# Gate blocks of the input projection in three float32r passes, with the convolution's transposes and the loads around them moved

## The chip, the cores and the metric

One core of one Trainium2 chip runs the whole block in one launch. The metric is device microseconds of that core for one execution; lower is better. The number given for a kernel is the median of its runs.

## The reference

The reference is one decoder block for 256 tokens of width 1024, all in float32. What matters here:

```python
xn = rmsnorm(h)
q, k, v, f_logit, conv_in, g_attn, g_conv = split(xn @ w_in)     # one projection
A = fox_attention(q, k, v, log_sigmoid(f_logit + b_forget)) @ w_attn_out
z = a * sigmoid(gate)                                            # conv_in = [a | gate]
C = silu(layernorm(causal_depthwise_conv31(z) + conv_b)) @ w_conv_out
h = h + (sigmoid(g_attn) * A + sigmoid(g_conv) * C) @ w_o
h = h + moe(rmsnorm(h))            # 32 experts, top 4 per token, clamped SwiGLU
h = h + sigmoid(rmsnorm(h) @ w_ple_gate) * (p @ w_ple_proj)
out = rmsnorm(h)
```

The attention has 8 heads of 64 and works in blocks of 128 queries. Each expert has a gate, an up and a down matrix of 1024 x 1024, so that all the experts' weights are 32 x 12 MB.

## The kernel before, in words

Every engine has its own program, written out by hand; semaphores with names order them. Within an engine the instructions run in the order in which they are written.

**Front.** The input projection is done in 18 column blocks of 256 columns (`BLOCKS`): four for the convolution's input, six for q, k and v (together 0 to 9, `FIRST_GATE` is 10), and eight for the gates `ga` and `gc` (10 to 17). The sync engine (SP) loads each block as 1 MB into one of eight slots of `ring_low`; block n waits until block n-8 has been multiplied (`block_done`). `project(n)` multiplies a block on TensorE and puts the result into bank 0 or 1, and ScalarE reads it out (`read_out`).

Blocks 1 to 9 are multiplied in three passes of type float32r. For this, ScalarE rounds the block into `w_parts_r` (`high_part`, L1006; four slots), VectorE subtracts that from the block to get the rest (`low_part`, L120), and TensorE adds up high x high, high x low and low x high. The block 0 and the gate blocks are multiplied directly as float32, straight from the slot, with neither ScalarE nor VectorE ahead of them.

**Attention units.** On TensorE the eight gate blocks are interleaved with the eight attention units: in iteration u come `project(10+u)`, the scores of unit u+1, the transposes of unit u's probabilities, and the product of unit u-1 with v. VectorE does in each iteration the softmax of unit u (maximum, then after ScalarE's exponentials the reciprocal and the scaling) and then a share of the convolution's taps: 124 instructions `convolve` (L1273) in all, of which 72 stand ahead of the units and 11 in each unit. TensorE turns the convolution to tokens (`conv_to_tokens`, L735) after unit 5; VectorE takes the layer norm's statistics and applies it (`ln_stats`, `ln_apply`, L1355 to L1368); TensorE turns it back (`conv_to_channels`, L743) ahead of the last `attend`. VectorE and ScalarE then do the swish (L1380, L1071, L1384), which ends in `silu_ready`.

**Branches and mixing.** `branch` (L772) multiplies by `w_attn_out` (branch A) and then by `w_conv_out` (branch C), 14 us each. VectorE multiplies both with the sigmoids of the gates and adds them (L1391 to L1398, `merge`), with the splitting of the experts' biases between the merges; `project_out` (L792) multiplies by `w_o`. Then come norm, router and the first expert (gather L300, products L333 and L354).

**Experts.** The weights of an expert come in six chunks of 2 MB (0 and 1 gate, 2 and 3 up, 4 and 5 down) into six places of one ring; the chunk of the next expert waits for `chunk_used`, which TensorE counts up after the last product with the one before it. Some 6 MB of gate weights of experts 13, 14 and 16 are loaded early into places that the front has left (`places_free`, L535).

**Places that share memory.** `w_parts_r` lies where `w_o` and later the experts' activations lie (`wide`). The split inputs `x_parts_r` lie where chunk 5 goes. Slots 2 and 3 of `ring_low` later hold `w_attn_out`, slots 4 and 5 `w_conv_out`; chunk 3 goes to slots 6 and 7, chunk 0 to slots 0 and 1. The biases of the experts (`bias_in`) go where the convolution was.

**The order of SP's loads before:** blocks, `w_o` (once block 9 is done), `w_attn_out`, `w_conv_out`, chunks 4 and 5, then after the last block chunks 3 and 0, after `silu_ready` the biases, after branch A `p` and chunk 1, after branch C `b_down` and chunk 2, and then the early gate weights.

Of the kernel before, what the change touches and what calls it, by code (L numbers as in the profile page):

```python
# [23 lines left out]
P = 128  # L24
# [7 lines left out]
def build_block(nc, x, p, norm_mix, w_in, b_forget, w_attn_out, conv_w, conv_b, conv_ln_g, conv_ln_b,  # L32
                w_conv_out, w_o, norm_ffn, w_router, b_router, w_gate, b_gate, w_up, b_up,
                w_down, b_down, norm_ple, w_ple_gate, w_ple_proj, norm_final, out):
    _, T, D = x.shape
# [7 lines left out]
    NT, KD, KA, KP = T // P, D // P, AW // P, PLE // P  # L43
# [7 lines left out]
    FRONT = 8  # L51
# [13 lines left out]
    FIRST_GATE = len(BLOCKS)  # L65
# [6 lines left out]
    with ExitStack() as ctx:  # L72
# [395 lines left out]
        def _(sp):  # L468
# [26 lines left out]
            def load_first(c):  # L495
                rows = mats[c // PER_MAT][0, 0, (c % PER_MAT) * ROWS:(c % PER_MAT + 1) * ROWS, :]
                sp.dma_start(ring_slot(c), rows.rearrange("(p k) n -> p (k n)", p=P)).then_inc(chunk_dma[c], 16)

            for n in range(FRONT, NB):
                load_block(n)  # L500
            sp.wait_ge(s["block_done"], FIRST_GATE)
            for half in range(2):
                rows = slice(half * 4, half * 4 + 4)
                sp.dma_start(w_o_sb[:, rows, :], w_o[0].rearrange("(k p) n -> p k n", p=P)[:, rows, :]
                             ).then_inc(wo_dma, 16)
            for slot, src, got in ((AO_SLOT, w_attn_out, ao_dma), (CO_SLOT, w_conv_out, co_dma)):
                sp.wait_ge(s["block_done"], FRONT + slot + 2)
                sp.dma_start(ring_low[:, slot:slot + 2, :].rearrange("p s (k n) -> p (s k) n", n=D),
                             src[0].rearrange("(k p) n -> p k n", p=P)).then_inc(got, 16)
            for c in (4, 5):  # L510
                load_first(c)
            sp.wait_ge(s["block_done"], NB)
            for c in (3, 0):
                load_first(c)
            sp.wait_ge(s["silu_ready"], 1)
            for part in range(3):
                for m, bias in enumerate((b_gate, b_up)):
                    sp.dma_start(bias_in[part * E:(part + 1) * E, m * D:(m + 1) * D], bias[0]).then_inc(bias_dma, 16)
            for c in [1, 2]:
                if c == AO_SLOT // 2:  # L520
                    sp.wait_ge(s["branch_a"], 1)
                    sp.dma_start(p_sb, p[0, 0].rearrange("(t p) d -> p t d", p=P)).then_inc(p_dma, 16)
                if c == CO_SLOT // 2:
                    sp.wait_ge(s["branch_c"], 4)
                    sp.dma_start(b_down_sb, b_down[0]).then_inc(bdown_dma, 16)
                load_first(c)
# [91 lines left out]
        def _(pe):  # L618
# [28 lines left out]
            def project(n):  # L647
# [6 lines left out]
                else:  # L654
                    pe.wait_ge(s["params_ready"], 1)
                if 0 < n < FIRST_GATE:
                    pe.wait_ge(s["x_low"], 2)
                    pe.wait_ge(s["w_low"], n)
                    w = [w_part(n, part) for part in range(2)]
                    rows = [x_parts_r[:, part] for part in range(2)]  # L660
                    products = [(0, 0), (0, 1), (1, 0)]
                else:
                    w, rows = [ring_low[:, n % FRONT, :].rearrange("p (k c) -> p k c", k=KD)], [hnT[:]]
                    products = [(0, 0)]
# [85 lines left out]
            for u in range(8):  # L750
                project(FIRST_GATE + u)
                if u < 7:
                    scores(u + 1, 0)
                turn_probs(u)
                if u < 7:
                    scores(u + 1, 1)
                if u >= 1:
                    attend(u - 1)
                if u == 5:
                    conv_to_tokens()  # L760
            conv_to_channels()
            attend(7)

            def branch(first_bank, mat, rows, got, ready, counts, done):

                for m in range(KD):
                    for k in range(KA):
                        if m == 0:
# [10 lines left out]

            branch(4, 0, attn_sb, ao_dma, "attn_ready", (2, 4, 6, 8), "branch_a")  # L780
            pe.wait_ge(s["block_out"], NB)
# [200 lines left out]
        def _(act):  # L982
# [50 lines left out]
            for n in range(FIRST_GATE):  # L1033
                read_out(n)
                if n and n + 4 < FIRST_GATE:
                    high_part(n + 4)
# [11 lines left out]
            for u in range(8):  # L1048
# [4 lines left out]
                for hh in range(2):  # L1053
                    nc.scalar.activation(probs[:, u % 2, hh, 0:nk], bank[4 + u % 2][:, hh * 256:hh * 256 + nk],
                                         ACT.Exp, bias=sm_stat[:, u % 2, 2 + hh:3 + hh], scale=SCALE,
                                         accum_out=sm_stat[:, u % 2, 4 + hh:5 + hh]).then_inc(s["probs_exp"], 1)
                read_out(FIRST_GATE + u)
                act.wait_ge(s["probs_turned"], u + 1)
                if u >= 2:
# [153 lines left out]
        def _(dve):  # L1213
# [115 lines left out]

            TAPS_FIRST, TAPS_UNIT = 72, 11  # L1330
            convolve(38, TAPS_FIRST - 38)

            def softmax(u):
                b, hp, qb = u % 2, u // 2, u % 2
# [6 lines left out]
                nc.vector.tensor_scalar(sm_stat[:, b, 2:4], sm_stat[:, b, 0:2], -SCALE, None,  # L1341
                                        ALU.mult).then_inc(s["row_max"], 1)
                dve.wait_ge(s["probs_exp"], 2 * u + 2)
                nc.vector.reciprocal(sm_stat[:, b, 0:2], sm_stat[:, b, 4:6]).then_inc(s["rows_recip"], 1)
# [26 lines left out]
            for u in range(8):  # L1371
                softmax(u)
                convolve(TAPS_FIRST + TAPS_UNIT * u, TAPS_UNIT)
                if u == 5:
                    ln_stats()
                if u == 6:
                    ln_apply()
            for m in range(4):
# [245 lines left out]
```

## Time and profile before

| | |
|---|---|
| median of 3 runs | 1178.15 us (1178.11 to 1178.45) |
| the profiled execution | 1179.59 us, of which the trace's span is 1177.8 us |
| TensorE busy | 1089.8 us (93% of the span) |
| VectorE, ScalarE busy | 289.8 us, 168.9 us |
| moved by the DMA engines | 439.87 MB, mean 373 GB/s |

A row of the stretches gives for each engine its busy time in that stretch with the number of instructions, then the granted clock of TensorE (1.00 is full speed), the mean busy share of the DMA engines and what they moved. A row of the chain gives start, duration and what ran; the chain is followed back from the last instruction. A row of the timeline gives start, duration, engine, line, operation, output and inputs with their shapes, and in brackets how long the engine was idle before it and who ended that.

### The profile page before, as it was taken

The numbers are of one execution on the slowest core, as the hardware profiler recorded it, in microseconds if no ns is written. First come the engines' busy times: TensorE is split into PE (matmuls) and PEld (weight loads), VectorE is DVE, ScalarE is ACT, GpSimd is POOL, SyncE is SP. The second block draws the span as 40 slices with busy tenths as digits, with TensorE's granted clock in tenths as the row PEclk, the third lists the DMA queues.
The fourth block names the chain that finished last, engine by engine and source line by source line (L and its number), as shares of the span: only waits on it lengthen the run. The fifth ranks groups of instructions, "written<-read, shape, count | busy, mean of one in ns | idle before, by whom it ended". The sixth has DMA issues, their size and how long they took to land.

```text
span 1177.8 us, 15592 instructions
## 1 busy us (share of the span) xinstructions
PE 1089.8 (93%) x6614; PEld 513.7 (44%) x6614; DVE 289.8 (25%) x585; ACT 168.9 (14%) x337; POOL 10.9 (1%) x35
## 2 busy tenths in 40 slices
PE   8999999899998888888899999999888888888797
PEld 6997785434333333333333333333333333333246
DVE  5986344511111111111111111111111111111037
ACT  5522221201000000000010011110000000000024
POOL 2000000000000000000000000000000000000000
PEclk8999999999999999999999999999999999999999
DMA  9774373699999999999999999999999999999970
GB/s 301 244 248 160 165 250 130 244 427 427 427 428 428 429 428 427 429 428 429 429 429 426 425 427 427 427 426 428 429 427 427 429 428 429 428 428 428 426 326 37
DMA packets 52831, 439.87 MB, mean 373 GB/s; under 512 B 5019, under 2 KB 23987, under 8 KB 27572
## 3 DMA queue, kind: packets, MB, share of 16 engines
q1 hardware_dynamic: 52500, 438.19, 89.8%
q10 hardware_dynamic: 288, 1.05, 0.3%
q8 instruction: 34, 0.56, 0.2%
q14 instruction: 9, 0.07, 0.0%
HBM read 438.17 MB, written 1.05 MB: 373 GB/s over the span
## 4 chain that ended last, share of the span: by engine, by line
PE 52%; DMA 44%; issue 1%; DVE 1%; ACT 1%; SPq 0%; POOL 0%; POOLq 0%; DVEq 0%
DMA ring_low<-in_w_up 44%; PE bank L333 20%; PE bank L671 10%; PE bank L354 7%; PE bank L772 2%; PE bank L792 2%; PE bank L364 2%; PE bank L300 2%; PE bank L953 1%; PE bank L702 1%; PE bank L829 1%; PE bank L341 1%; ACT wide L422 1%; DMA reg_c<-in_conv_w 1%; PE bank L319 1%
## 5 line engine op out<-in xcount | busy, mean ns | idle before, releaser
L333 PE MATMUL bank<-ring_low,wide 128*64 128x512 f32 x2000 | 451.2, 596 | 48.9 <-DMA ring_low<-in_w_up 43.6
L333 PEld LDWEIGHTS bank<-ring_low,wide 128*64 128x64 f32 x2000 | 139.8, 137 | 339.2 <-issue 239.4
L354 PE MATMUL bank<-ring_high,wide 128*64 128x512 f32 x1024 | 226.8, 595 | 21.3 <-ACT wide L422 21.3
L354 PEld LDWEIGHTS bank<-ring_high,wide 128*64 128x64 f32 x1024 | 70.7, 137 | 155.9 <-issue 127.9
L399 DVE TENSOR_SCALAR wide<-bank 128x512 f32<-128x512 f32 x32 | 22.1, 692 | 463.3 <-PE bank L333 463.3
L403 DVE TENSOR_SCALAR wide<-bank 128x512 f32<-128x512 f32 x32 | 22.1, 692 | 221.8 <-PE bank L333 221.8
L671 PE MATMUL bank<-hnT,ring_low 128*128 128x256 f32 x288 | 66.0, 388 | 0.8 <-DVE hnT L1228 0.8
L300 PEld LDWEIGHTS bank<-sel,wide 128*128 128x128 bf16 x1536 | 53.7, 118 | 24.9 <-issue 24.9
L364 PE MATMUL bank<-wide 64*128 64x512 f32 x256 | 63.9, 616 | 0.0
L416 ACT ACTIVATE wide<-bank 128x256 f32<-128x256 bf16 x32 | 12.3, 384 | 352.5 <-PE bank L310 352.5
L671 PEld LDWEIGHTS bank<-hnT,ring_low 128*128 128x128 f32 x288 | 55.2, 194 | 9.5 <-DVE hnT L1228 1.2
L300 PE MATMUL bank<-sel,wide 128*128 128x64 bf16 x1536 | 57.1, 198 | 0.9 <-DVE sel L387 0.9
L412 ACT ACTIVATE wide<-wide 128x512 f32<-128x512 f32 x32 | 20.2, 630 | 245.9 <-DVE wide L399 245.9
L427 ACT ACTIVATE wide<-bank,gate_slot 128x512 f32<-128x512 f32 x32 | 22.0, 688 | 226.5 <-PE bank L354 226.5
L1273 DVE SCALAR_TENSOR_TENSOR reg_d<-reg_d,params 128x256 f32<-128x256 f32 x120 | 48.5, 479 | 0.0
L394 DVE TENSOR_TENSOR wide<-bank,params 128x512 f32<-128x512 f32 x32 | 22.1, 692 | 75.4 <-PE bank L310 75.1
L671 PE MATMUL bank<-x_parts_r,w_parts_r 128*128 128x256 f32 x224 | 40.7, 284 | 0.0
L364 PEld LDWEIGHTS bank<-wide 64*128 64x128 f32 x256 | 21.9, 186 | 40.4 <-issue 39.8
L671 PEld LDWEIGHTS bank<-x_parts_r,w_parts_r 128*128 128x128 f32 x224 | 35.0, 192 | 0.5 <-issue 0.4
L671 PE MATMUL bank<-x_parts_r,ring_parts 128*128 128x256 f32 x112 | 31.7, 283 | 0.0
L319 PE MATMUL bank<-reg_a,hot 96*64 96x512 bf16 x128 | 25.6, 388 | 2.9 <-issue 2.9
L792 PE MATMUL bank<-wide,reg_e 128*128 128x512 f32 x64 | 28.0, 594 | 0.0
(233 smaller groups left out, 678.1 us busy)
## 6 DMA issues: line engine op xcount, KB each, us to landing
ring_high<-in_w_down SPq DMA_DIRECT2D x64, 2048.0 KB, 21.8
ring_low<-in_w_up SPq DMA_DIRECT2D x64, 2048.0 KB, 25.6
ring_low<-in_w_gate SPq DMA_DIRECT2D x61, 2048.0 KB, 24.4
ring_low<-in_w_in SPq DMA_DIRECT2D x18, 1024.0 KB, 8.4
wide<-in_w_o SPq DMA_DIRECT2D x2, 2048.0 KB, 13.1
ring_low<-in_w_ple_gate SPq DMA_DIRECT2D x4, 1024.0 KB, 17.0
ring_low<-in_w_attn_out SPq DMA_DIRECT2D x1, 2048.0 KB, 8.2
ring_low<-in_w_conv_out SPq DMA_DIRECT2D x1, 2048.0 KB, 8.9
```

Source lines behind the costliest of these rows:

```text
L300: last = nc.tensor.matmul(bank_x[:, k * SLOTS:(k + 1) * SLOTS], x_parts[:, t, part, features(k)], sel[:, b, t, 0, :], start=n == 0, stop=n ...
L319: nc.tensor.matmul(dst[n * 64:(n + 1) * 64, :], hot[:, b, :], bias3[:, which * D + n * HALF:which * D + (n + 1) * HALF], start=True, stop= ...
L333: last = nc.tensor.matmul(dst[n * 64:(n + 1) * 64, :], xT[:, GROUP * c + kk, :], at[:, col + n * HALF:col + (n + 1) * HALF], start=False, ...
L354: last = nc.tensor.matmul(bank_y[n * 64:(n + 1) * 64, :], hT[:, k % 4, (k // 4) * 64:(k // 4 + 1) * 64], ring_slot(slot)[:, kk * D + n * H ...
L364: last = nc.tensor.matmul(acc_bank[t][n][:, :], selT[n * 64:(n + 1) * 64, b, t * P:(t + 1) * P], y_sb[n * 64:(n + 1) * 64, :], start=first ...
L394: nc.vector.tensor_tensor(xT, bank_x[:, :].rearrange("p (k s) -> p k s", k=KD), bcast(g_ffn, SLOTS), ALU.mult).then_inc(s["xT_ready"], 1)
L399: nc.vector.tensor_scalar(g_clip, bank_g[:, :], SWIGLU_LIMIT, None, ALU.min).then_inc(s["gclip_ready"], 1)
L403: nc.vector.tensor_scalar(u_clip, bank_u[:, :], SWIGLU_LIMIT, -SWIGLU_LIMIT, ALU.min, ALU.max).then_inc(s["uclip"], 1)
L671: last = nc.tensor.matmul(dst[:, j * BLK:(j + 1) * BLK], a, b, start=k == 0 and q == 0, stop=k == KD - 1 and q == len(products) - 1)
L772: last = nc.tensor.matmul(bank[first_bank + m // 2][:, (m % 2) * T:(m % 2 + 1) * T], out_mat(mat)[:, k, m * P:(m + 1) * P], rows[:, k, :], ...
L792: last = nc.tensor.matmul(bank[4 + 2 * t + n][:, :], sig_a[:, k, t * P:(t + 1) * P], w_o_sb[:, k, n * HALF:(n + 1) * HALF], start=k == 0, ...
L1273: ins = nc.vector.scalar_tensor_tensor(out=conv[:, m, :], in0=z_pad[:, m, j:j + T], scalar=tap(j, m), in1=conv[:, m, :], op0=ALU.mult, op1 ...
```

## The change

All eight gate blocks are now multiplied in the same three float32r passes as blocks 1 to 9. So ScalarE makes eight more high parts (four behind the reads of blocks 6 to 9, four within the units behind the read of the block, ahead of the copy of the turned probabilities), and VectorE eight more low parts: that of block 10 ahead of the units, those of 11 to 17 inside units 0 to 6, between the maximum and the scaling of the softmax, which is cut into two functions for this. The convolution's taps are spread anew: 66 ahead of the units, 8 in each (2 remain for unit 7). The turn to tokens, the layer norm's statistics and its application come behind the last unit, and the turn back to channels sits in the middle of branch A (`halfway`).

On SP the loads go in another order: after the blocks come `w_attn_out`, `w_conv_out`, chunk 4, chunk 3 and, after the last block, `w_o` (its place now holds high parts until then). After `silu_ready` come the biases, and behind them chunk 5 (its place now holds the split inputs until the last block), chunk 0, `p` and chunk 1, `b_down` and chunk 2.

```diff
-            sp.wait_ge(s["block_done"], FIRST_GATE)
+            for slot, src, got in ((AO_SLOT, w_attn_out, ao_dma), (CO_SLOT, w_conv_out, co_dma)):
+                sp.wait_ge(s["block_done"], FRONT + slot + 2)
+                sp.dma_start(ring_low[:, slot:slot + 2, :].rearrange("p s (k n) -> p (s k) n", n=D),
+                             src[0].rearrange("(k p) n -> p k n", p=P)).then_inc(got, 16)
+            load_first(4)
+            sp.wait_ge(s["block_done"], FRONT + 2 * 3 + 2)
+            load_first(3)
+            sp.wait_ge(s["block_done"], NB)
             for half in range(2):
...
-            for c in (4, 5):
-                load_first(c)
-            sp.wait_ge(s["block_done"], NB)
-            for c in (3, 0):
-                load_first(c)
             sp.wait_ge(s["silu_ready"], 1)
...
-            for c in [1, 2]:
+            for c in (5, 0, 1, 2):
...
-                if 0 < n < FIRST_GATE:
+                if n:
                     pe.wait_ge(s["x_low"], 2)
                     pe.wait_ge(s["w_low"], n)
...
-                if u == 5:
-                    conv_to_tokens()
-            conv_to_channels()
+            conv_to_tokens()
             attend(7)
...
                 for m in range(KD):
+                    if m == KD // 2 and halfway:
+                        halfway()
...
-            branch(4, 0, attn_sb, ao_dma, "attn_ready", (2, 4, 6, 8), "branch_a")
+            branch(4, 0, attn_sb, ao_dma, "attn_ready", (2, 4, 6, 8), "branch_a", conv_to_channels)
...
-                if n and n + 4 < FIRST_GATE:
+                if n:
                     high_part(n + 4)
...
                 read_out(FIRST_GATE + u)
+                if FIRST_GATE + u + 4 < NB:
+                    high_part(FIRST_GATE + u + 4)
...
-            TAPS_FIRST, TAPS_UNIT = 72, 11
+            TAPS_FIRST, TAPS_UNIT = 66, 8
             convolve(38, TAPS_FIRST - 38)
-
-            def softmax(u):
+            low_part(dve, FIRST_GATE)
...
             for u in range(8):
-                softmax(u)
+                softmax_max(u)
+                if FIRST_GATE + 1 + u < NB:
+                    low_part(dve, FIRST_GATE + 1 + u)
+                softmax_scale(u)
                 convolve(TAPS_FIRST + TAPS_UNIT * u, TAPS_UNIT)
-                if u == 5:
-                    ln_stats()
-                if u == 6:
-                    ln_apply()
+            ln_stats()
+            ln_apply()
```

## Rows read from the trace of the kernel before

**Rows 1.** The page: shares of the chain that ended last, by engine

```profile
PE 52%; DMA 44%; issue 1%; DVE 1%; ACT 1%; SPq 0%; POOL 0%; POOLq 0%; DVEq 0%
```

**Rows 2.** Stretches: PE, PEld, DVE, ACT, POOL busy, clock, DMA share, GB/s

```profile
77.40:153.40 76.00, 76.00 (x403) 60.27 (x402) 37.15 (x105) 18.37 (x57) 0.71 (x1) 1.00 0.49 186
...
200.00:210.00 10.00, 10.00 (x43) 5.94 (x42) 5.45 (x13) 3.40 (x3) 0.00 (x0) 1.00 0.00 0
...
225.00:230.00 5.00, 5.00 (x26) 1.67 (x24) 0.99 (x7) 0.00 (x0) 0.00 (x0) 1.00 0.31 69
...
230.00:1098.00 868.00, 800.72 (x4988) 301.95 (x4984) 118.46 (x242) 77.75 (x190) 0.00 (x0) 1.00 1.01 428
```

**Rows 3.** The chain that ended last, in order of time: start, us, what

```profile
41.33 34.74 PE bank L671 x288
...
77.47 6.96 PE bank L671 x32
...
86.45 6.96 PE bank L671 x32
...
95.49 7.10 PE bank L671 x32
...
134.30 6.91 PE bank L671 x32
...
151.73 1.02 PE bank L743 x8
...
153.34 27.82 PE bank L772 x128
181.16 20.60 PE bank L792 x48
...
214.37 0.55 POOL stat L584
...
316.13 23.95 DMA ring_low<-in_w_up
```

**Rows 4.** Timeline of VectorE between the last q, k, v blocks and unit 1

```profile
55.50 2.29 DVE L120 TENSOR_TENSOR ring_parts<-ring_low,w_parts_r 128x2048 fp32r<-128x2048 f32 x1
...
75.08 3.25 DVE L1273 SCALAR_TENSOR_TENSOR reg_d<-reg_d,params 128x256 f32<-128x256 f32 x8
...
86.48 0.69 DVE L1337 TENSOR_REDUCE sm_stat<-bank 128x2 f32<-128x512 f32 x1 [1.58 <-PE bank L705]
...
88.67 0.62 DVE L1347 TENSOR_SCALAR reg_b<-reg_b,sm_stat 128x256 f32<-128x256 f32 x2
```

**Rows 5.** Timeline of ScalarE: a high part, a read of a gate block

```profile
53.57 1.90 ACT L1006 ACTIVATE w_parts_r<-ring_low 128x2048 fp32r<-128x2048 f32 x1
...
84.46 0.60 ACT L1031 ACTIVATE reg_e<-bank 128x512 f32<-128x512 f32 x1 [4.63 <-PE bank L671]
```

**Rows 6.** Timeline of VectorE from the layer norm to the last merge

```profile
133.90 1.30 DVE L1355 BATCH_NORM_STATS2 stat<-bank 128x6 f32<-128x512 f32 x2 [7.55 <-PE bank L735]
...
135.51 0.17 DVE L1361 TENSOR_SCALAR stat<-stat 128x2 f32<-128x2 f32 x1
...
143.34 1.53 DVE L1368 TENSOR_SCALAR reg_a<-bank,stat 128x512 f32<-128x512 f32 x2 [5.57 <-PE bank L705]
...
156.34 1.23 DVE L1384 TENSOR_TENSOR reg_a<-reg_d 128x1024 f32<-128x1024 f32 x1 [2.09 <-ACT reg_d L1071]
167.39 2.48 DVE L1391 TENSOR_TENSOR reg_e<-reg_e,bank 128x512 f32<-128x512 f32 x4 [9.82 <-PE bank L772]
...
183.12 0.69 DVE L1398 TENSOR_TENSOR reg_e<-reg_e 128x512 f32<-128x512 f32 x1
```

**Rows 7.** DMA issues: what, queue, count, KB each, median us to landing

```profile
wide<-in_w_o SPq DMA_DIRECT2D x2, 2048.0 KB, 13.1
...
reg_d<-in_b_gate SPq DMA_DIRECT2D x3, 128.0 KB, 7.4
...
reg_a<-in_b_down SPq DMA_DIRECT2D x1, 128.0 KB, 2.4
```

More of the change, by code:

```diff
@@ L505, in _ @@
                              ).then_inc(wo_dma, 16)
[L506 to L509, printed above, removed]
-            for c in (4, 5):
-                load_first(c)
-            sp.wait_ge(s["block_done"], NB)
-            for c in (3, 0):
-                load_first(c)
             sp.wait_ge(s["silu_ready"], 1)
@@ L758, in _, with branch @@
                     attend(u - 1)
-                if u == 5:
-                    conv_to_tokens()
-            conv_to_channels()
+            conv_to_tokens()
             attend(7)
-            def branch(first_bank, mat, rows, got, ready, counts, done):
+            def branch(first_bank, mat, rows, got, ready, counts, done, halfway=None):
                 for m in range(KD):
+                    if m == KD // 2 and halfway:
+                        halfway()
                     for k in range(KA):
@@ L1328, in _, with softmax_max @@
                                     ALU.subtract).then_inc(s["cum_parts"], 1)
-            TAPS_FIRST, TAPS_UNIT = 72, 11
+            TAPS_FIRST, TAPS_UNIT = 66, 8
             convolve(38, TAPS_FIRST - 38)
-            def softmax(u):
+            low_part(dve, FIRST_GATE)
+            def softmax_max(u):
                 b, hp, qb = u % 2, u // 2, u % 2
@@ L1342, in softmax, with softmax_scale @@
                                         ALU.mult).then_inc(s["row_max"], 1)
+            def softmax_scale(u):
+                b, qb = u % 2, u % 2
+                nk = (qb + 1) * P
                 dve.wait_ge(s["probs_exp"], 2 * u + 2)
```

## The prediction

> **What bounds the kernel now.** I read first the page's chain of waits by engine [rows 1]: 52% TensorE, 44% DMA, little else. So there are two regimes, and the next question is where each holds. The chain in order of time [rows 3] answers it: up to 316 us nearly every piece is TensorE's, after that long pieces of DMA follow. The stretches [rows 2] say the same from the other side. In the attention units (77.4 to 153.4) TensorE is busy for 76.00 of 76.00 us at clock 1.00, while the DMA engines are busy 0.49 of the time; from 230 to 1098 they are busy 1.01 at 428 GB/s, and the chain's long pieces there are theirs. What must be seen is the seam: from 200 to 210 the DMA engines move nothing, from 225 to 230 they are at 0.31. They are idle there because the next expert's chunks wait for the places that TensorE frees with its first expert. So the saturated stretch begins when TensorE gets there, not when earlier bytes are done. A microsecond off TensorE's front starts the long transfer a microsecond earlier.
>
> **The blocks on TensorE.** The eight gate blocks stand on the chain as two pieces of 6.96, five of 7.10 and one of 6.91 [rows 3]: 56.33 us. The same shape in three passes is on the chain too: 34.74 us for six blocks, 5.79 each [rows 3]. Eight of them are 46.32 us. Saving: 10.01 us. Both figures are at clock 1.00, with all the copies of the high and low parts running beside them, so I take them as they are.
>
> The ratio is 0.82, not 3/4. At three quarters the saving would be 56.33/4 = 14.1 us; but a pass in this form takes 34.74/288 = 120.6 ns, a quarter of a float32 product only 7.04/16/4 = 110 ns [rows 3]. The Trainium skill, FP8 and Floating Point Precision, section TensorE Precision Notes, counts four passes through the array for a true FP32 product; by that count alone dropping one saves the quarter, where the rows give 10.01. I keep the rows.
>
> **The first new wait.** `project(10)` now waits for the low part of block 10, and VectorE makes it behind 66 taps. Before, taps 64 to 71 run from 75.08 for 3.25 us [rows 4], 0.41 each. Two of them remain there, until 75.89; a low part takes 2.29 [rows 4], so it is ready at 78.2. TensorE would begin the block at 77.47 [rows 3]. The wait is 0.7 to 0.9 us with the signalling; I take 0.8. Queued behind it on TensorE is everything, so this is paid in full. The lower bound is 0, should VectorE come to its taps earlier; the upper one is 1.5, should it come later by about half of what it idled ahead of unit 1 (1.58).
>
> **Feeding the other seven.** ScalarE: a high part is 1.90, the read of a block 0.60 [rows 5]. The four made in the early blocks fall into idle time (a block lasts 5.79 there, read and high part take 2.50). The four in the units delay the copy of the turned probabilities and the next exponentials by 1.90 us each; queued behind are `attend`, a unit later, and VectorE's scaling. ScalarE works 18.37 us in these 76 [rows 2] and gets 7.6 more, so it keeps up.
>
> VectorE is tighter. In unit 1 it goes from the maximum (86.48) to the end of the scaling (88.67 + 0.62) in 2.81 us, part of which is waiting for the exponentials [rows 4]. Of these 2.81, the reduction is 0.69 and the scaling 0.62; the 1.5 between them are small steps and the wait. Now a low part of 2.29 goes in between, where it covers that waiting, and eight taps follow, 3.25: 2.81 + 2.29 + 3.25 = 8.35 us if nothing is covered, some 7.3 if about 1 of the 1.5 is (my estimate). TensorE's unit will be 5.79 plus what stands between blocks: 8.98 − 6.96 = 2.02 and 9.04 − 6.96 = 2.08 in the first two [rows 3], on average (153.34 − 77.47 − 56.33 − two turns of 1.02)/8 = 2.2 [rows 3], hence 8.0. So VectorE keeps up by 0.7 us a unit, or lacks 0.35 if nothing is covered. Besides, low part 11+u is wanted only at the end of block 10+u, over two microseconds after it can be done. I price the feed at 0, with 0 and 7 x 0.35 = 2.5 us as the bounds. Nothing is to be gained.
>
> **The layer norm behind the units.** The turn to tokens (1.02, as the turn back [rows 3]) just moves along TensorE. All 124 taps are through before it: VectorE has two taps left in the last unit, and its low parts are done. Then come statistics until 135.51 + 0.17 from 133.90, 1.78 us; the power on GpSimd, 0.55 as in its other use [rows 3]; the application, 1.53 [rows 6]: 3.9 us. What hides it is the last `attend` and half of branch A, 27.82/4 = 7.0 us [rows 3]. That leaves 3 us; were they gone, each further microsecond would be paid.
>
> After the turn back, VectorE and ScalarE need until 156.34 + 1.23 from 151.73, 5.8 us, to reach the end of the swish [rows 3, 6]. The cover is the turn itself (1.02) and the second half of branch A (7.0): 2 us to spare ahead of branch C. ScalarE's two sigmoids of the gates follow its part of the swish; if each takes what a copy of that size takes (1.90 [rows 5]), they end with branch A, within half a microsecond, and VectorE, which before idled 9.82 us for branch A alone [rows 6], then loses its head start. TensorE doesn't see that: `project_out` asks for the merges one after another, and its first six of eight parts take 20.60 (four pairs for one half of the tokens, two for the other [rows 3]), so it comes to the fourth pair at 181.16 + 3 x 3.43 = 191.5, while the last merge was done at 183.12 + 0.69 = 183.8 [rows 6]: 7.7 us to spare. Cost 0 as long as these hold, with 0 and 2 as the bounds (the whole of the two spare microseconds missed once more).
>
> **SP's order.** Every load moved past another one counts here. `w_o` (two of 2 MB, median 13.1 us [rows 7]) now starts with the last block done, at about 140 (78.2 + 7 x 8.0 + 5.8), and is wanted at the end of branch C, some 31 us later: hidden. The biases wait for `silu_ready` as before, at about 155. They were 7.4 us in landing behind two chunks; alone, a load of this size took 2.4 [rows 7]. VectorE wants them after its four products of branch A, at 2.5 us behind branch A (167.39 + 2.48 [rows 6]). With 2.4 they land just in time, with 7.4 some 4 us late, and both are within the 7.7 us that the last merge has to spare. Cost 0 at either end. Chunks 5, 0, 1 and 2 come behind: 8 MB, some 20 us at 428 GB/s, the last of them released by branch C as before. Branch C and `project_out` alone, 13.9 + 20.6 us [rows 3], lie between the swish and the first expert. Hidden. `w_attn_out`, `w_conv_out` and chunks 4 and 3 are wanted tens of microseconds later than they land.
>
> **The sum.** 10.0 − 0.8 = 9.2 us. The profiled execution took 1179.59, giving 1170.4; it lies 1.44 above the median of the runs, 1178.15. Against that median: **1169.0 us**.
>
> **Rivals.**
> - *The transfers hide it.* If the DMA engines already had a backlog when TensorE reaches the first expert, the 9.2 us would come back as waits for chunks, at the first long DMA piece of the chain (316 us): 1178. For it: 44% of the chain is DMA, and 8 MB of chunks now start later. The Trainium skill, Perfetto Trace Analysis, section Roofline, holds that a single core is bounded by its 16 DMA engines at about 435 GB/s; by that rule the long stretch, at 428, has nothing to give, and the trace agrees. Against it: 0 GB/s from 200 to 210 [rows 2], with nothing new placed there.
> - *The feed or the layer norm gives part back.* VectorE misses in most units, 2.5 us, or application or swish come late by 1 to 3 beyond their spare 3 and 2: 1170.5 to 1174. For it: the spare times are small against the steps they are worked out from. Against: each is positive.
> - *VectorE becomes the bound: slower.* Place: the wait of `project(11)` to `project(17)` for low parts. Each microsecond of its unit beyond 8.0 costs seven. At 9.3 all is lost; from 9.7 on the kernel is slower, at 10.0 by 7 x 2.0 − 9.2 = 4.8 us, 1183. For it: it is the engine that gets 18 us of low parts. Against: its sum of rows ends at 8.35.
> - *The full quarter.* The gate blocks come at three quarters of their time: 14.1 − 0.8 = 13.3, 1164.9. Against: the measured 5.79 of the same shape.
>
> **How the numbers follow.** Chances: forecast 0.74, its own range 1167 to 1171 (wait 0 to 1.5, feed up to 1); part given back 0.14; transfers hide it 0.06; VectorE the bound 0.03; the full quarter 0.03. The range of 8 in 10 takes the forecast and most of the part given back: 1166.8 to 1173. A measurement of this kernel tells 0.2%, 2.4 us, from no change. Faster: forecast, full quarter and nearly all of the part, 0.90; same 0.06; slower 0.04.
>
> **What would show it.** Right: gate blocks of 5.8 us; a single idle of TensorE of under 1 us ahead of block 10, none ahead of 11 to 17; branch A beginning near 143 and the first expert some 9 us earlier; the long DMA stretch as long as before. Wrong: TensorE idle in the units with VectorE's low part as releaser; TensorE waiting at the turn back for the application, or ahead of branch C for the swish; a merge waiting for the biases; a DMA piece on the chain ahead of the first expert, or more of them after it.

## The result: faster, by less than half of the forecast

| | before | after |
|---|---|---|
| median of 8 runs each, side by side | 1178.95 us (1178.11 to 1181.47) | 1174.87 us (1173.14 to 1176.40) |
| the profiled execution | 1179.59 us, span 1177.8 | 1174.52 us, span 1172.8 |

The ratio is 0.9963, with 95% between 0.9954 and 0.9971: 4.4 us faster, where 9.2 were forecast. The median of 1174.87 lies above the range of 1166.8 to 1173. In the two profiled executions it is 5.07 us.

### The profile page after: what moved, and what is told of

The parts are those of the page before. It is cut to its first block, busy times and chain, and to the rows that moved or that the text cites. A ratio compares the mean times of both kernels' runs of the same rounds, so it can differ in the third digit from the quotient of the medians.

```text
span 1172.8 us, 15880 instructions
## 1 busy us (share of the span) xinstructions
PE 1081.0 (92%) x6742; PEld 513.3 (44%) x6742; DVE 307.4 (26%) x593; ACT 182.6 (16%) x345; POOL 10.9 (1%) x35
## 4 chain that ended last, share of the span: by engine, by line
PE 49%; DMA 44%; DVE 3%; issue 2%; ACT 1%; SPq 0%; POOL 0%; POOLq 0%; DVEq 0%
DMA ring_low<-in_w_up 44%; PE bank L333 21%; PE bank L354 7%; PE bank L669 7%; PE bank L770 2%; PE bank L790 2%; PE bank L364 2%; PE bank L300 2%; DVE reg_d L1273 1%; PE bank L951 1%; PE bank L827 1%; PE bank L700 1%; PE bank L341 1%; DVE ring_parts L120 1%; ACT wide L422 1%
## 5 line engine op out<-in xcount | busy, mean ns | idle before, releaser
L333 PE MATMUL bank<-ring_low,wide 128*64 128x512 f32 x2000 | 451.2, 596 | 50.4 <-DMA ring_low<-in_w_up 42.7
L333 PEld LDWEIGHTS bank<-ring_low,wide 128*64 128x64 f32 x2000 | 140.0, 137 | 340.4 <-issue 243.2
L669 PE MATMUL bank<-x_parts_r,w_parts_r 128*128 128x256 f32 x480 | 87.8, 285 | 0.8 <-DVE ring_parts L120 0.8
L669 PEld LDWEIGHTS bank<-x_parts_r,w_parts_r 128*128 128x128 f32 x480 | 74.8, 192 | 2.5 <-issue 2.4
L669 PE MATMUL bank<-x_parts_r,ring_parts 128*128 128x256 f32 x240 | 67.9, 283 | 0.0
L669 PEld LDWEIGHTS bank<-x_parts_r,ring_parts 128*128 128x128 f32 x240 | 46.0, 192 | 0.0
L364 PEld LDWEIGHTS bank<-wide 64*128 64x128 f32 x256 | 21.9, 186 | 40.4 <-issue 39.8
L120 DVE TENSOR_TENSOR ring_parts<-ring_low,w_parts_r 128x2048 fp32r<-128x2048 f32 x17 | 38.7, 2286 | 2.1 <-ACT w_parts_r L1004 2.1
L1004 ACT ACTIVATE w_parts_r<-ring_low 128x2048 fp32r<-128x2048 f32 x17 | 32.3, 1905 | 1.7 <-DMA ring_low<-in_w_in 1.7
```

The costliest lines, as they stand in the source:

```text
L120: nc.vector.tensor_tensor(ring_parts[:, n % FRONT, :], ring_low[:, n % FRONT, :], w_parts_r[:, n % 4, :], ALU.subtract).then_inc(s["w_low" ...
L333: last = nc.tensor.matmul(dst[n * 64:(n + 1) * 64, :], xT[:, GROUP * c + kk, :], at[:, col + n * HALF:col + (n + 1) * HALF], start=False, ...
L364: last = nc.tensor.matmul(acc_bank[t][n][:, :], selT[n * 64:(n + 1) * 64, b, t * P:(t + 1) * P], y_sb[n * 64:(n + 1) * 64, :], start=first ...
L669: last = nc.tensor.matmul(dst[:, j * BLK:(j + 1) * BLK], a, b, start=k == 0 and q == 0, stop=k == KD - 1 and q == len(products) - 1)
L1004: nc.scalar.activation(w_parts_r[:, n % 4, :], ring_low[:, n % FRONT, :], ACT.Copy).then_inc(s["w_high"], 1)
```

## The profile after

**The front.** The chain that ended last, of the kernel after, in order of time (start, us, what); it answers to [rows 3]. `L669` are the products of the projection, `L733` and `L741` the turns, `L770` the branches, `L333` the experts' gate and up products.

```profile
42.82 5.96 PE bank L669 x48
...
77.44 2.21 DVE ring_parts L120
...
79.79 5.99 PE bank L669 x48
...
87.80 5.81 PE bank L669 x48
...
144.13 1.02 PE bank L733 x8
...
145.74 7.11 PE bank L770 x32
152.85 0.87 PE bank L741 x8
153.72 20.72 PE bank L770 x96
...
217.57 7.09 PE bank L333 x32
...
309.41 23.62 DMA ring_low<-in_w_up
```

Each gate block is now one piece of 48 passes. The eight are 5.99, 5.81, 5.95, 5.94, 5.95, 5.94, 5.95 and 5.94: 47.47 us where [rows 3] had 56.33. VectorE's low part stands on the chain ahead of the first of them, and the timeline of TensorE says how long that cost:

```profile
79.79 0.48 PE L669 MATMUL bank<-x_parts_r,w_parts_r 128*128 128x256 f32 x2 [0.83 <-DVE ring_parts L120]
```

0.83 us. After that no other engine stands on the chain until the turn back has run in the middle of branch A. The first expert begins 6.71 us earlier than before: at 217.57, where the chain of before has its first piece of that line at 224.28,

```profile
224.28 7.09 PE bank L333 x32
```

and the first long DMA piece 6.72 earlier (309.41 against 316.13 in [rows 3]). So what TensorE gains in the front does reach the long transfer, to a hundredth. The stretches answer to [rows 2]; the starts are moved along by those 6.71 us, the last end by 7.50:

```profile
193.29:203.29 10.00, 10.00 (x43) 5.94 (x42) 5.46 (x13) 3.40 (x3) 0.00 (x0) 1.00 0.00 0
...
223.29:1090.50 867.21, 800.70 (x4988) 302.01 (x4984) 118.64 (x242) 77.75 (x190) 0.00 (x0) 1.00 1.01 428
```

The pause of the DMA engines is still there, and the long stretch still runs at 428 GB/s.

Only 6.71 arrive, not 8.86 − 0.83 = 8.03, because block 4 began 1.49 us later in this execution (42.82, in [rows 3] 41.33), ahead of anything that the change touches. Counted from block 4 to the first expert it is 182.95 us before and 174.75 after: 8.20, the sum of 8.86 − 0.83 and of 0.17 in smaller pieces (the turn back takes 0.87 inside the branch where it took 1.02).

**The end.** This is the part that the prediction never looked at. The chain of the kernel before, from the last products in the loop over the experts to the gate and up products of the last expert, which stands behind the loop:

```profile
1103.56 7.09 PE bank L354 x32
1110.65 2.86 issue
...
1114.15 3.90 PE bank L333 x11
1118.06 1.67 issue
1119.73 11.98 PE bank L333 x53
```

and the same place in the kernel after:

```profile
1096.10 7.09 PE bank L354 x32
1103.19 3.09 issue
...
1106.68 1.72 PE bank L333 x7
1108.40 4.00 issue
1112.40 14.23 PE bank L333 x57
```

Behind the last product of the loop over the experts TensorE twice stands still with nothing to wait for that the profile shows ("issue"). The first stop is about the same. The second has grown from 1.67 to 4.00, and it comes after 7 products, not after 11. Of the 7.46 us that the loop ends earlier (1103.19 against 1110.65), the end gives 2.46 back: from the loop's last product to the end of the span it is 69.61 us, before 67.15.

Why there? At this point TensorE leaves the loop and takes one of two branches. The helper that every engine uses:

```python
def finish_passes(eng, body, last, tail, between=None, straight=None):
    ...
    with eng.If(n > SLOTS):
        last()
        with eng.Fori(0, E) as e:
            ...
        if between:
            between()
        tail()
    with eng.Else():
        ...
            last()
            tail()
```

The first branch is for an expert with more than 64 tokens (`SLOTS`). None has as many here, so the engine jumps over the whole first branch, a loop of all experts' products and a copy of the tail. The DMA engines show what it jumps into. The page lists a queue that carries instructions; before, and then after:

```profile
q8 instruction: 34, 0.56, 0.2%
```

```profile
q8 instruction: 35, 0.57, 0.2%
```

One piece more, some 16 KB of code; TensorE has 128 products more, with as many weight loads (6614 and 6742). In short windows each piece can be found by its packet, since a packet is counted where it starts. Before, in the windows 1110.8 to 1111.0 and 1116.6 to 1117.3 (packets, MB, share of 16 engines):

```profile
q8 instruction: 1, 0.02, 33.4%
...
q8 instruction: 1, 0.02, 9.5%
```

After, in the windows 1103.6 to 1103.8 and 1109.9 to 1110.2:

```profile
q8 instruction: 1, 0.02, 34.4%
...
q8 instruction: 1, 0.02, 22.9%
```

A packet takes 1.1 us of one engine (0.344 x 16 x 0.2, 0.229 x 16 x 0.3). In both kernels one starts 0.2 to 0.6 us after the loop's end, and TensorE goes on some 2.6 us after that; the next starts some 6 us after the first, and TensorE goes on 2.2 to 3.1 us after that. So the second piece of code is there about 9.1 us after the loop's end, whatever stands in the first (1119.73 − 1110.65 = 9.08; 1112.40 − 1103.19 = 9.21). What stands in the first piece is all that covers it: 11 products before, 7 after.

## The experiments

The first theory is this one, the far jump: the change has moved the last expert's code against the borders of the fetched pieces. The rival: the end is longer for a reason that belongs to the change itself (other loads, other memory, later buffers), and the place of the code has nothing to do with it. A second question goes with it: do the moves of the convolution and of the loads cost anything of their own?

| kernel | median, us | ratio to before (95%) | block 4 to first expert | loop's end to end of span |
|---|---|---|---|---|
| before | 1178.95 | | 182.95 | 67.15 |
| after | 1174.87 | 0.9963 (0.9954 to 0.9971) | 174.75 | 69.61 |
| a_fill8 | 1174.63 | 0.9960 (0.9947 to 0.9973) | 174.73 | 70.49 |
| a_fill16 | 1169.40 | 0.9918 (0.9904 to 0.9932) | 175.51 | 63.78 |
| b_fill4 | 1181.70 | 1.0017 (1.0008 to 1.0027) | 182.96 | 70.62 |
| b_fill20 | 1177.91 | 0.9983 (0.9973 to 0.9993) | 182.96 | 66.77 |
| a_moves | 1177.91 | 0.9973 (0.9962 to 0.9984) | 183.01 | 65.35 |
| a_taps63 | 1168.24 | 0.9897 (0.9882 to 0.9911) | 174.59 | 63.83 |
| a_swap | 1168.76 | 0.9896 (0.9880 to 0.9911) | 176.22 | 64.22 |
| b_swap | 1177.88 | 0.9980 (0.9971 to 0.9989) | 182.96 | 64.24 |
| best | 1168.73 | 0.9901 (0.9885 to 0.9918) | 174.51 | 64.41 |
| a_warm | 1168.65 | 0.9912 (0.9897 to 0.9927) | 174.72 | 63.80 |
| b_warm | 1176.11 | 0.9966 (0.9954 to 0.9978) | 182.96 | 64.84 |
| best_warm | 1165.64 | 0.9894 (0.9879 to 0.9910) | 173.92 | 64.36 |

The ratio is to the kernel before as it ran beside each group (its median there was between 1179.62 and 1180.22 for the experiments). The two columns on the right come from the chain of each profile. Kernels with `a` are made from the kernel after, with `b` from the kernel before.

**Filler in the branch that is never entered: a_fill8, a_fill16, b_fill4, b_fill20.** Nothing that runs is changed; TensorE's code behind that branch moves by so many products.

```diff
-            finish_passes(pe, further, last_one, tail)
+            finish_passes(pe, further, last_one, tail, lambda: pe_stay_warm(16))
```

> The changed kernel with 16 filler products (32 instructions) written into the branch of TensorE's program that is never entered, so that only the place of the code behind it shifts. In the profile of the changed kernel, TensorE waits 3.1 us at the entry of the last expert's straight code and 4.0 us again after 7 of its products, 9.2 us after the entry. Theory one (the second wait is the arrival of the next piece of instructions; only the products left in the first piece cover it): the entry now falls just behind the border of a piece, the second wait is gone, and the time drops by 3 to 4 us, to about 1171. Theory two (the missing 4 to 5 us of the forecast lie in the front: a later start and slower gate blocks): no change, about 1174.9, and the two waits stay.

> The changed kernel with 8 filler products (16 instructions) in the branch that is never entered. Theory one (arrival of instructions): the entry comes nearer to the border of the piece, fewer products stand ahead of the second wait (7 become none or few), and that wait grows from 4.0 to 5 or 6 us: 1 to 2 us slower than the changed kernel, 1176 to 1177. Theory two (the loss lies in the front): no change, 1174.9.

> The kernel before with 4 filler products (8 instructions) in the branch that is never entered: the number by which the last expert's products come nearer to the border, if the changed kernel's second wait stands after 7 products and that of the kernel before after 11. Theory one (arrival of instructions): second wait 1.7 becomes about 4 us, the kernel is about 2.4 us slower than before. Theory two (the loss lies in the front): same time as before.

> The kernel before with 20 filler products (40 instructions) in the branch that is never entered. Theory one (arrival of instructions): the entry falls behind the border, the second wait (1.67 us) is gone, 1.5 us faster than before. Theory two (the loss lies in the front): same time as before.

The chains behind the loop's end, in that order: a_fill16,

```profile
1101.62 2.93 issue
...
1104.96 3.46 PE bank L333 x16
...
1108.44 18.98 DMA ring_low<-in_w_ple_gate
```

a_fill8,

```profile
1103.30 2.81 issue
...
1106.52 5.49 issue
1112.01 8.57 PE bank L333 x32
```

b_fill4,

```profile
1109.17 2.85 issue
...
1112.43 1.72 PE bank L333 x7
1114.15 3.89 issue
1118.03 15.66 PE bank L333 x57
```

and b_fill20:

```profile
1111.22 3.42 issue
...
1115.29 9.48 PE bank L333 x24
```

The products between the two stops count the shift exactly: 11 in the kernel before, 7 with four fillers, and then the two stops are those of the kernel after, to a quarter of a microsecond; 7 in the kernel after, none with eight. With 16 and with 20 the second stop is gone: the border no longer falls among these products. The kernel before, with four products that never run, is slower by 0.17%; the kernel after, with 16 of them, faster than the kernel before by 0.82%. The rival falls: nothing but the place of code differs here.

In a_fill8 the stop of 5.49 in place of 4.00 left the median where it was, and the forecast of 1 to 2 us more missed; in the profile the end is 0.88 longer (70.49 against 69.61). There too the second piece of code is there at about the same time, 8.71 us after the loop's end (1112.01 − 1103.30): the longer stop only stands where the kernel after has its 7 products. b_fill20 shows another side of it. The stop is gone, and yet 24 products take 9.48 us, which at full clock take 5.2 (32 take 6.87 elsewhere). Its stretch from 1116 to 1120 (busy PE, clock, DMA share, GB/s):

```profile
1116.00:1120.00 4.00, 4.00 (x12) 0.50 1.00 418
```

Behind the stop of 3.42 us the clock was at 0.50, the lower of the two levels (1.2 GHz). In a_fill16, behind a stop of 2.93, it stayed at 1.00. So the end of b_fill20 is only 0.38 us shorter than that of the kernel before (66.77 against 67.15), and the median gained no more than 0.17%. The length of the stop doesn't decide it: behind 2.87 us in b_warm (further down) the clock was at 0.73 from 1116 to 1120, behind 3.07 in a_warm at 1.00.

**The moves without the passes: a_moves.** The gate blocks are float32 products again, and all else is as after (with 20 fillers, to take the second stop away).

```diff
-                if n:
+                if 0 < n < FIRST_GATE:
                     pe.wait_ge(s["x_low"], 2)
...
-                if n:
+                if n and n + 4 < FIRST_GATE:
                     high_part(n + 4)
...
-            low_part(dve, FIRST_GATE)
```

> The changed kernel with the gate blocks multiplied in float32 again (no high and low parts for blocks 10 to 17); the moved transposes and layer norm, the spread of the taps and the order of the loads stay as changed, and 20 filler products in the branch never entered put the last expert's code where it had no second wait in the kernel before. Theory one (the moves cost nothing, the passes make the whole front gain): as the kernel before with the same filler, about 1178, gate blocks of 6.9 to 7.1 us, no wait at the turn back or ahead of branch C. Theory two (the moves take part of the gain back): 1 to 3 us slower than that, with TensorE waiting there.

Its chain, from the first gate block to branch C:

```profile
78.77 6.96 PE bank L669 x32
...
152.21 1.02 PE bank L733 x8
...
153.82 7.10 PE bank L770 x32
160.93 0.87 PE bank L741 x8
161.80 20.72 PE bank L770 x96
```

Everything is on TensorE, and nothing is waited for. From the first gate block to branch A it is 75.05 us, and 75.92 with the turn back of 0.87 that now comes later; before it was 75.87 with the turn back inside (77.47 to 153.34 in [rows 3]). The moves of the convolution and of the loads cost nothing. The passes are what brings the time.

**The branches exchanged: a_swap, b_swap.** If the jump over the unused branch is what costs, the straight path should stand first.

```diff
-            with eng.If(n > SLOTS):
-                last()
-                ...
-            with eng.Else():
+            with eng.If(n < SLOTS + 1):
                 if straight:
                     straight()
                 else:
                     last()
                     tail()
+            with eng.Else():
+                last()
+                ...
```

> The changed kernel with the two branches at the end of every engine's program exchanged: the straight path stands first, behind the loop, and the passes for over-full experts after it. Theory one (both waits are instructions fetched behind a far jump): the first wait of 3 us shrinks or goes, and with it the second; 3 to 7 us faster than the changed kernel, 1168 to 1171, bounded then by the loads for the last stage. Theory two (the first wait belongs to leaving the loop, wherever the code behind it stands): a first wait of 3 us stays, and the second depends on the place of the border: 1171 to 1176.

> The kernel before with the two branches at the end of every engine's program exchanged in the same way. Theory one (waits behind a far jump): 3 to 4.5 us faster than before, 1175 to 1176. Theory two (leaving the loop costs it): a first wait of 3 us stays; within 2 us of before. In either case, the difference to the changed kernel with exchanged branches is the change's own effect without the code's place: 8 us if the gain of the front (8.9 from the passes less 0.8) reaches the end, 4 to 5 if it does not.

a_swap, and then b_swap:

```profile
1097.79 7.09 PE bank L354 x32
...
1105.10 3.46 PE bank L333 x16
...
1108.57 22.12 DMA ring_low<-in_w_ple_gate
```

```profile
1102.67 7.09 PE bank L354 x32
...
1109.97 3.46 PE bank L333 x16
...
1113.45 22.11 DMA ring_low<-in_w_ple_gate
```

Both stops are gone in both. That shows the far jump to be the cause: the same code at another place, entered without the jump over the loop, runs on without a stop. (Whether a shorter jump would cost as much isn't shown.) What comes up in their place is the load of `w_ple_gate`, which needs a place of the ring that the last expert has left; it bounds the end at 64.2 us in both: 2.9 less than in the kernel before, 5.4 less than in the kernel after. This load lands 25.8 us after the loop's end in both, and just so in a_fill16 (1108.44 + 18.98 − 1101.62 = 25.80), which still has its first stop of 2.93 us. So the first stop alone is hidden behind the load; what the kernel after pays is the second stop and the lower clock behind it (0.60 from 1112 to 1116). In the medians b_swap is 0.20% faster than before, 2.4 us, where 3 to 4.5 were forecast.

a_swap has also a surprise in the front. Its wait ahead of block 10 is the same as in the kernel after (0.84), but the block behind it took 7.47 us (first line, of the chain), and the stretch from 80 to 84 tells why:

```profile
79.51 7.47 PE bank L669 x48
...
80.00:84.00 4.00, 4.00 (x23) 0.57 0.50 175
```

The clock was at 0.57 there; in the kernel after, with the same wait, it kept 1.00. So the wait and the block's loss behind it come to 2.3 us in this profile, where the wait was priced at 0.8. That the wait brought the clock down isn't shown.

**No wait ahead of block 10: a_taps63.** Three taps fewer stand ahead of VectorE's low part (with 16 fillers).

```diff
-            TAPS_FIRST, TAPS_UNIT = 66, 8
+            TAPS_FIRST, TAPS_UNIT = 63, 8
```

> The changed kernel with 16 filler products in the branch never entered, and 63 taps ahead of the attention units where the change has 66. Theory one (the wait at block 10 is paid in full, 0.83 us): that wait is gone from the profile, and the time is 0.8 us below the filled kernel without this, about 1168.6. Theory two (it is absorbed later by the transfers): as the filled kernel, 1169.4.

The wait is gone and the block takes 5.81 us; the ratio, 0.9897 against 0.9918 of a_fill16, has its interval overlapping with that one's. The chain reaches block 11 in 43.96 us from block 4, where the kernel after takes 44.98: 1.02 less, 0.83 of wait and 0.18 of the block (5.99 to 5.81). The last gate block still begins 1.02 earlier, so the taps that are now left for the end delay nothing. From block 4 to the first expert it is 0.92 less than in a_fill16, but only 0.16 less than in the kernel after. In a_fill16, a_taps63 and best the clock fell to 0.50 between 206 and 212 us, and filler products of TensorE in front of the first expert (10 of them in 4.27 us) held it back by some 0.8.

**Both together, and both kernels again: best, after_look, before_look.** best is a_swap with 63 taps.

> The changed kernel with exchanged branches at the end and 63 taps ahead of the units. Theory one (the wait at block 10 reaches the end also where the last stage is bound by its loads, since these start with the last expert): 0.8 us under the kernel with exchanged branches alone, and up to 2.3 where the clock fell after that wait (block 10 took 7.47 instead of 5.98 us there): 1166.5 to 1168. Theory two (the loads at the end set the time by themselves): as the kernel with exchanged branches, 1168.8.

> The changed kernel again, for one more profile. Theory one (the start of the front varies by chance: the first block took 24.4 us or 26 to 27 with its three followers in both families): blocks 4 to 9 begin anywhere between 39.8 and 42.9. Theory two (the change makes the start later): they begin at 42 to 43 again. The gate blocks stay at 5.8 to 6.0, the wait ahead of block 10 at 0.8, the second wait of the last expert at 4.0 after 7 products.

> The kernel before again, for one more profile. Theory one (chance): blocks 4 to 9 begin anywhere between 39.8 and 42.9. Theory two (the change makes the start later): at 40 to 41.5 as in the four profiles of this family so far. The second wait of the last expert stays near 1.7 after 11 products.

best measured 1168.73, no less than a_swap with its 1168.76, where 1166.5 to 1168 were forecast if the wait is paid to the end. In its profile the front is 1.71 us shorter than a_swap's (174.51 against 176.22), but the profiled run of a_swap is the slowest of its four; so the medians don't show what the wait is worth. The kernel after took 1174.43 once more, the kernel before 1178.93. The two profiles repeat the pattern: the second piece of code 8.46 us after the loop's end after (1112.01 − 1103.55) and 9.17 before (1119.06 − 1109.89), and from block 4 to the first expert again 174.75 and 182.96. Only the start differs: block 4 began at 43.16 after, at 40.86 before.

**The start: a_warm, b_warm, best_warm.** In all profiles the start of block 4 varies between 39.8 and 43.2. Ahead of the first block TensorE runs 11 products without use and then idles 1.7 to 3.2 us until the parameters land; about there the clock drops to 0.50 for a while in most profiles. With 18 such products the idle time was 0.25, 0.97 and 1.66 us (fillers of 9 and 13 keep the code's place).

```diff
-        WARM = 11
+        WARM = 18
```

> The changed kernel with 18 instead of 11 products ahead of the parameters' landing, so that TensorE idles some 0.3 to 1 us there and not 1.8 to 2.8, and 9 filler products in the branch never entered, which puts the last expert's code where the 16 put it before. Theory one (late starts are chance: the clock falls after the idle stretch at 7 to 9 us, at a moment that varies): the clock stays at 1.00 in the first 20 us, blocks 4 to 9 begin at 39 to 41, as in the kernel before with the same products; about 1167.5 to 1169, with the scatter of the start gone. Theory two (the change makes the start later): they begin 1.3 us later than in the kernel before with the same products.

> The kernel before with 18 instead of 11 products ahead of the parameters' landing and 13 filler products in the branch never entered (in all as 20, where the second wait was gone). Theory one (chance): blocks 4 to 9 begin at 39 to 41 as in the changed kernel with the same products, about 1176.5, and the difference between the two is 8 us (8.9 from the passes less the wait of 0.8). Theory two (the change makes the start later): this one begins 1.3 us earlier than the changed one, and the difference is 6.7.

> The changed kernel with exchanged branches, 63 taps ahead of the units and 18 products ahead of the parameters' landing. Theory one (the clock's fall at the start is paid in full): 1 to 2.5 us under the same without the added products (1168.7), 1166 to 1167.5. Theory two (the last stage's loads or the long transfers absorb it): 1168.7.

It did not hold the clock each time. The stretch from 16 to 18 us (busy PE, clock, DMA share, GB/s) in the kernel after, and then in best_warm:

```profile
16.00:18.00 2.00, 2.00 (x6) 0.50 1.07 358
```

```profile
16.00:18.00 2.00, 2.00 (x11) 1.00 1.08 360
```

In best_warm it stayed at 1.00, and block 4 began at 39.81; in a_warm and b_warm it was at 0.50 there, and block 4 began at 41.66 and 42.59. But before_look, with 11 products, kept 1.00 there too and began at 40.86. So how much the longer warming gives is not shown.

Nor is it shown whether the change itself moves the start. With 11 products, block 4 began at 40.2 to 41.5 in the five profiles made from before (mean 40.8), and at 39.8 to 43.2 in the eight made from after (mean 42.2). The two repeats lean the same way (40.86 and 43.16), which speaks for the theory that the change makes the start later. The pair with 18 products has it the other way around (42.59 in b_warm, 41.66 in a_warm), and nothing of the change stands ahead of that moment in the programs. Whether the 1.3 us between the means are chance stays open.

best_warm, with the straight path first, 63 taps and 18 warming products, has the lowest median, 1165.64 us. Its five runs lie at 1165.3 to 1165.6 and at 1168.8 to 1169.8, and its ratio of 0.9894 (0.9879 to 0.9910) can't be told from that of a_swap or a_taps63.

**The change without the accident of its place.** Three pairs have the second stop in neither kernel, one has no stop at all: a_fill16 to b_fill20 0.9918/0.9983 (7.7 us), a_swap to b_swap 0.9896/0.9980 (9.9), a_fill16 to a_moves 0.9918/0.9973 (6.5), a_warm to b_warm 0.9912/0.9966 (6.4). Only a_swap and b_swap have the same end in the profiles (64.22 and 64.24). In the other three pairs the kernel with the passes kept its clock behind the first stop and the other one did not, and its end is 3.0, 1.6 and 1.0 us shorter, which is no work of the passes. What the change is worth by itself is therefore known only as some 6 to 10 us; the rows of the front give 8.86 − 0.83 = 8.0, the start left out.

## Why the prediction was wrong, point by point

- **What bounds the kernel: right up to the last expert.** 6.71 us at the first expert became 6.72 at the first long DMA piece; the stretch at 428 GB/s had no backlog from the front. The rival of the transfers falls. That rival was weighed with a ceiling of about 435 GB/s for the 16 DMA engines of a single core, which the Trainium skill states (Perfetto Trace Analysis, section Roofline). The traces agree: the long stretch runs at 428 GB/s in both kernels and is only 0.75 us shorter.
- **The blocks on TensorE: the term was mis-sized.** "Eight of them are 46.32 us. Saving: 10.01 us." Measured: 47.47 and 8.86. The 5.79 came from six blocks in one row. Each gate block stands alone among attention products, and the rows of before already show 0.14 between two places there (6.96 and 7.10), which the passes keep (5.81 and 5.95); like for like, 6.96 became 5.81 and 7.10 became 5.95, 1.15 each. The full quarter didn't come: 5.95/7.10 is 0.84. Here too the rows decide, not the count of passes.
- **The first new wait: right.** 0.83 against 0.8 forecast. Behind it the block takes 0.18 longer (5.99, without the wait 5.81), and 1.5 us longer in a_swap, where the clock fell; neither was foreseen.
- **The feed: right.** No wait of TensorE in the blocks 11 to 17, in any of these chains.
- **Layer norm, turn back, swish: right.** Branch A begins 0.59 behind the turn to tokens and branch A's second half directly behind the turn back; a_moves prices all of it at nothing.
- **SP's order: right.** No load on the chain between the front and 309 us; a_moves again.
- **The sum: the step that failed most is one that isn't in it.** It goes on the full 9.2 from the first expert to the end, with "the long DMA stretch as long as before" as the only thing behind it. That holds (777.98 us from 309.41 to 1087.39, before 778.73), but the two stops behind the loop, 4.5 us of the chain of before, were not read, and what the added instructions do to the place of the code behind them has no term. The second stop took 2.33 us more (4.00 − 1.67), the whole end 2.46. Without that stop, by 16 fillers, the kernel after measures 1169.40, inside the range.
- **Where the rest went.** In the profiled pair 5.0 of the 9.2 us arrive, by the spans. Missing are 1.15 of the blocks, 1.49 at the start of block 4, whose cause is open, and 2.46 at the end; 0.17 in the front and 0.75 in the long DMA stretch came on top.

The Trainium skill, Runtime: NRT & Kernel Launch, section Instruction fetch mechanics, says that instructions come in blocks of 16 KiB by the engine's own DMA queue, that a taken branch to a target outside the fetched window stalls until its block has come, and that crossing a border between blocks is mostly hidden. The traces agree with the first two: pieces of 0.02 MB, a stop of 2.8 to 3.4 us behind the jump, none where the straight path stands first. With the third they don't, at this place: the border cost 1.48 to 5.49 us, and the measurement decides.

## What to carry to other kernels

Follow the chain of before to its last line before summing: a stop marked "issue" behind a loop or a branch can belong to the place of the code, and any edit that adds instructions ahead of it moves that place. (Not every such piece does: one of 7.95 to 7.96 us stands near the end of the chain in all sixteen profiles.) Let the path that is always taken stand first, and time two versions of a change against each other only after a few never-executed instructions have shown that neither sits on a border. Take the duration of a product from a row where it has the same neighbours as in the new place.

## What the runs showed of the hardware

- Behind a far jump, with the DMA engines at 1.00 and 426 GB/s, the first piece of code costs a stop of 2.8 to 3.4 us, and the next is there 8.5 to 9.2 us after the jump, though its own packet takes 1.1 us. Why the second packet starts 6 us after the first stays open.
- Behind short stops the clock can be at its lower level, and their length doesn't tell: it was so for a while after 3.42 us in b_fill20 and 2.87 in b_warm, not after 2.93 in a_fill16 and 3.07 in a_warm; it was after 0.84 in a_swap, not after 0.83 in the kernel after. A lower clock once cost 1.5 us (a block of 7.47 for 5.99) and once 4.3 (24 products in 9.48 for 5.2).
- A float32r pass of 128 x 256 takes 120.6 ns in a row of six blocks, and 121 to 125 per pass in blocks that stand alone (5.81/48, 5.99/48).
